# Prompt attention: a wide unit's transposes in one run behind the value products of one unit back, and ScalarE's first copy between its two exponentials

## The chip, the core and the metric

The kernel runs on one NeuronCore of one Trainium2 chip. The metric is device time in microseconds (us). Before the change three runs took 1767.96, 1774.18 and 1785.27 us, a median of 1774.18. The engines are named as the profile names them: PE (TensorE, matrix products and transposes; PEld its weight loads), DVE (VectorE), ACT (ScalarE), POOL (GpSimd) and SP (SyncE, which here issues DMAs). Each runs its own program in order and waits on semaphores that the others raise.

## What is computed

The kernel is one layer of a decoder trunk with three token mixers. The change touches one piece: the attention of the prompt (1024 tokens, 8 heads of width 64 in 2 groups), which has a compressed, a selected and a sliding-window branch.

```python
SEQ = 1024; C_HEADS = 8; C_KV_HEADS = 2; C_DH = 64
SLC_BLK = 64; SLC_TOPN = 16; WINDOW = 512; Q_BLK = 128

def masked_softmax(s, mask):
    s = jnp.where(mask, s.astype(jnp.float32), NEG_INF)
    return jnp.where(mask, jax.nn.softmax(s, axis=-1), 0.0)

# selected branch, per block of queries: up to 16 blocks of 64 keys, which at 1024 tokens is every past block
s = jnp.einsum('btghd,bgtjd->bghtj', qg, ksel) * ATT_SCALE
p = masked_softmax(s, mask)
o = jnp.einsum('bghtj,bgtjd->btghd', p.astype(vsel.dtype), vsel)

# window branch, per block of 128 queries: keys of the last 512 positions
s = jnp.einsum('bnqghd,bnkgd->bghnqk', qb, kb) * ATT_SCALE
p = masked_softmax(s, mask)
o = jnp.einsum('bghnqk,bnkgd->bnqghd', p.astype(vb.dtype), vb)

oc = g3[:, :, 0] * o_cmp + g3[:, :, 1] * o_slc + g3[:, :, 2] * o_win
```

## The kernel before

The program goes through stages one after another: the projections of queries, keys and values, the attention of the prompt (from about 255 to 540 us of the span), the attention of the samples with the output gates' products beside it, and then the two other mixers and the output products. None of the lines that change issues a transfer.

**Units.** The attention of the prompt is a list `AU` of 72 units. For each of 8 blocks `t` of 128 queries there is one unit of the compressed branch (`k` 0, all heads), four of the selected branch (`k` 1) and four of the window branch (`k` 2). Each of the latter takes one head of either group against `n` blocks of 128 keys: `n` is t + 1 for the selected branch and at most 5 for the window branch. `wide(u)` (L224) is true where `n` is over 4. That holds for the 8 units of branches 1 and 2 in each of the last four query blocks, 32 units in all; 28 of them are followed by another wide unit. In a wide unit the scores of the two heads take all four PSUM banks that scores have (0 to 3), so one wide unit's scores can't be computed until both exponentials of the unit ahead have read theirs. A narrow unit takes two, and two units alternate.

**One unit's path.** PE writes the scores (`scores`, L1194, products at L1210 and mask products at L1215). DVE takes the smallest value of each row, for each head apart when the unit is wide (`maxes`, L2209). ACT takes the exponential of each head with that value as its bias (`exps`, L1756), into `PR`, one of two buffers. PE transposes the result block by block (`transposes`, L1225). The 2n blocks go in fills of up to four: a fill is one PSUM bank, and there are just two such banks, bank 4 (`ta`), emptied by ACT (`ta_out`, L1765), and bank 5 (`tv`), emptied by DVE (`tv_out`, L2219). Both empty into `PT`, also two buffers. Fills alternate between the two banks through the whole list (`fills`, L261), so a unit with three fills leaves the next one beginning on the other bank. A bank's next fill waits until its copy is through. Last, PE multiplies by the values (`pv`, L1246), once all fills of that unit are copied. Behind a group of four heads ACT copies the output bank (`o_taken`, L1773), PE turns it back (`turn_back`, L1255), and DVE divides and gates it (`o_out`).

**Order.** Each engine has its own loop, written out by hand. In pass `u`, PE does the scores of u + 1, the first two fills of unit u, the value products of unit u - 1, the other fills of u. DVE does the row minima of u + 1, its copies of u, then outputs. ACT, where u + 1 is wide, does its copy among the first two fills of u, both exponentials of u + 1, its copy among the other fills of u.

Of the kernel before, what the change touches and what calls it, by code (L numbers as in the profile page):

```python
# [220 lines left out]
NU = len(AU)  # L221


def wide(u):  # L224

    return u < NU and AU[u][0] > 0 and AU[u][4] > 4


def score_bank(u, g, c):

    return 2 * g + c // 4 if wide(u) else 2 * (u % 2) + g
# [21 lines left out]
def p_blocks(u):  # L253

    return AU[u][4] * (2 if AU[u][0] else 1)
# [5 lines left out]
def fills(u):  # L261

    nb = p_blocks(u)
    return [((FILLS[u] + f) % 2, range(4 * f, min(4 * f + 4, nb))) for f in range(FILLS[u + 1] - FILLS[u])]


def group_end(u):

    return 0 <= u < NU and AU[u][0] > 0 and AU[u][2] == 3


def layer_program(nc, ctx, a, o):
# [249 lines left out]
    def e(name):  # L522

        if name not in ev:
            ev[name] = sem(name)
        return ev[name]  # L540
# [464 lines left out]
    def _(pe):  # L1005
# [188 lines left out]
        def scores(u):  # L1194
            k, t, hh, k0, n = AU[u]
            if score_users_before(u) >= 0:
                pe.wait_ge(e("p_exp"), EXPS[score_users_before(u) + 1])
            tc = slice(P * t, P * t + P)
            if k == 0:
                bank = ps[:, score_bank(u, 0, 0), :]  # L1200
                for i in range(4):
                    mm(bank[:, P * i:P * i + P], lhsT=QT[:, i, tc], rhs=KCB, start=(i == 0), stop=True, skip_group_check=True)
                last = mm(bank.rearrange("p (h c) -> p h c", c=64), lhsT=IDB, rhs=CMB[:, t, :].unsqueeze(1).to_broadcast([P, 8, 64]),
                          start=False, stop=True, skip_group_check=True)
            else:
                for c in range(0, n, 4):
                    w = min(4, n - c)
                    for g in range(2):
                        gp = slice(64 * g, 64 * g + 64)
                        mm(ps[:, score_bank(u, g, c), 0:P * w], lhsT=QRT[gp, hh, tc],  # L1210
                           rhs=KTT[gp, 1 + k, P * (k0 + c):P * (k0 + c + w)], start=True, stop=True)
                places = ([(0, EDGE)] if k == 2 and n == 5 else []) + [(n - 1, CAUS)]
                for j, mask in places:
                    for g in range(2):
                        last = mm(ps[:, score_bank(u, g, 4 * (j // 4)), P * (j % 4):P * (j % 4) + P], lhsT=IDB, rhs=mask, start=False, stop=True, skip_group_check=True)  # L1215
            last.then_inc(e("scored"), 1)

        def transposes(u, some):
            k, t, hh, k0, n = AU[u]
            for way, blocks in some:  # L1220
                pe.wait_ge(e("p_exp"), EXPS[u] + 1 + (blocks[-1] >= n))
                rg = (ta, tv)[way]
                rg.acquire(pe)
                for i, j in enumerate(blocks):
                    last = nc.tensor.transpose(ps[:, 4 + way, P * i:P * i + P], PR[:, u % 2, P * j:P * j + P], ID)  # L1225
                last.then_inc(rg.full, 1)
# [3 lines left out]
        def pv(u):  # L1230
            k, t, hh, k0, n = AU[u]
            oi = 3 * t + k
            for rg, n_ in ((ta, need[u][0]), (tv, need[u][1])):
                if n_:
                    pe.wait_ge(rg.free, n_)
            if oi >= 2 and hh == 0:
                pe.wait_ge(e("o_used"), oi - 1)
            bank = 6 + oi % 2
            if k == 0:
                for i in range(4):  # L1240
                    last = mm(ps[:, bank, P * i:P * i + P], lhsT=PT[:, u % 2, P * i:P * i + P], rhs=VCB, start=True, stop=True)
            else:
                vc = 384 if k == 1 else 640
                for i in range(n):
                    for g in range(2):
                        last = mm(ps[64 * g:64 * g + 64, bank, P * hh:P * hh + P], lhsT=KV[:, k0 + i, vc + 64 * g:vc + 64 * g + 64],  # L1246
                                  rhs=PT[:, u % 2, P * (g * n + i):P * (g * n + i) + P], start=(i == 0), stop=(i == n - 1))
            last.then_inc(e("pv_done"), 1)

        def turn_back(u):  # L1250

            k, t, hh, k0, n = AU[u]
            pe.wait_ge(ot_taken, ot_before[0] + 2 * t + k)
            for i in range(4):
                last = nc.tensor.transpose(ps[:, 6 + (3 * t + k) % 2, P * i:P * i + P], OTB[:, P * i:P * i + P], ID)  # L1255
            last.then_inc(e("o_turned"), 1)
# [6 lines left out]
        for u in range(NU + 2):  # L1263
            if u + 1 < NU:
                scores(u + 1)
            if u < NU:
                transposes(u, fills(u)[:2])
            if 1 <= u <= NU:
                pv(u - 1)
            if u < NU:  # L1270
                transposes(u, fills(u)[2:])
                need.append((ta.p, tv.p))
                t_done.append((ta.p, tv.p))
            if group_end(u - 2):
                turn_back(u - 2)
# [328 lines left out]
        for m in range(3):  # L1604
            for dp in range(4):
                u = U_BR[4 * m + dp]
# [48 lines left out]
    def _(act):  # L1655
# [82 lines left out]
                st(A(CAUS, CC[:, 1536:1664], CP))  # L1738
                st(A(EDGE, CC[:, 1664:1792], CP))

        def exps(u):
            k, t, hh, k0, n = AU[u]
            act.wait_ge(e("nm_ready"), MINIMA[u] + 1)
            if u >= 2:
                for rg, n_ in ((ta, t_done[u - 2][0]), (tv, t_done[u - 2][1])):
                    if n_:
                        act.wait_ge(rg.full, n_)
            if k == 0:
                st.fire(A(PR[:, u % 2, 0:512], SC, ACT.Exp, scale=-1.0), e("p_exp"))
            else:  # L1750
                for g in range(2):
                    if g and wide(u):
                        act.wait_ge(e("nm_ready"), MINIMA[u] + 2)
                    b = score_bank(u, g, 0)
                    src = ps[:, b:b + 2, :].rearrange("p b c -> p (b c)")[:, 0:P * n]
                    st.fire(A(PR[:, u % 2, P * n * g:P * n * g + P * n], src, ACT.Exp, bias=NM[:, 4 * (u % 2) + g:4 * (u % 2) + g + 1], scale=-1.0,  # L1756
                              accum_out=SM[:, t % 2, 8 * k + 2 * hh + g:8 * k + 2 * hh + g + 1]), e("p_exp"))

        def ta_out(u, some):
            for way, blocks in some:  # L1760
                if way == 0:
                    ta.take(act)
                    if u >= 2:
                        act.wait_ge(e("pv_done"), u - 1)
                    st.fire(A(PT[:, u % 2, P * blocks[0]:P * blocks[-1] + P], ps[:, 4, 0:P * len(blocks)], CP), ta.free)  # L1765

        def o_taken(u):

            k, t, hh, k0, n = AU[u]
            act.wait_ge(e("pv_done"), u + 1)  # L1770
            if 2 * t + k >= 2:
                act.wait_ge(e("o_used"), before_group(3 * t + k))
            st.fire(A(OTB, ps[:, 6 + (3 * t + k) % 2, :], CP), ot_taken)  # L1773

        def before_group(oi):

            return oi if oi % 3 == 2 else oi - 1

        exps(0)
        for u in range(NU + 2):  # L1780
            if group_end(u - 2):
                o_taken(u - 2)
            if u < NU and wide(u + 1):
                ta_out(u, fills(u)[:2])
            if u + 1 < NU:
                exps(u + 1)
            if u < NU:
                ta_out(u, fills(u)[2:] if wide(u + 1) else fills(u))

        dsts = [CMT[:, 0, 0].rearrange("p j m -> p m j"), CMT[:, 1, 0].rearrange("p j m -> p m j"), KST[:, 0:512], KWT]  # L1790
        def keys_out(b, i):
# [860 lines left out]
```

## Time and profile before

| | |
|---|---|
| median of 3 runs | 1774.18 us (1767.96 to 1785.27) |
| the profiled execution, its own time | 1768.32 us |
| its span | 1766.5 us |
| PE busy, share of the span | 1609.8 us, 91% |
| DVE, ACT, POOL busy | 900.7, 562.1, 476.1 us |
| granted TensorE clock, mean | 0.971 |
| attention of the prompt | about 255 to 540 us of the span |
| its part with wide units | about 349 to 540 us |

The timeline rows give a start in us from the beginning of the span, a duration in us, the engine, the line, the operation and the tiles written and read, and how many instructions are merged in the row. Brackets hold the idle time of that engine just ahead and the engine, tile and line that ended it. A matmul on 32-bit data is recorded as two, so 24 of them in a row of L1246 are 12 products. The idle time of an engine that isn't the one waited for costs nothing.

### The profile page before, as it was taken

Reading aid. Unit: us, or ns where it says so; the run is one execution under the profiler, and the core shown is the slowest. Engines: PE = TensorE matmul, PEld = TensorE weight load, DVE = VectorE, ACT = ScalarE, POOL = GpSimd, SP = SyncE. Lnnn points to the kernel's source line nnn. Section 1 sums busy time; section 2 is a strip of 40 time slices with the busy share of each in tenths; the row PEclk is TensorE's granted clock in tenths of the full one; section 3 lists DMA queues with packets and bytes.
Section 4 is the critical chain, followed back from the end, with each engine's and each line's share of the span. In section 5 each row is a group of like instructions: output and inputs, shape, how many; then the busy total and the mean of one; then the engine's idle time right before and its main releaser. Section 6 shows DMA issues by size and latency. Waiting matters only on the chain.

```text
span 1766.5 us, 30522 instructions
## 1 busy us (share of the span) xinstructions
PE 1609.8 (91%) x11996; PEld 1418.5 (80%) x11996; DVE 900.7 (51%) x1431; ACT 562.1 (32%) x1111; POOL 476.1 (27%) x461
## 2 busy tenths in 40 slices
PE   6899988989898899999989998989899998899997
PEld 2798975666666777878879998979888988899997
DVE  1551366666652223332222358776874366457587
ACT  0312125544441223332211234435353468000100
POOL 2012101000002112111122256675764213125500
PEclk9899999999998999999999999989999999999999
DMA  9321120000003434444324311212122111543422
GB/s 302 124 70 49 26 85 1 1 1 1 1 1 91 128 110 124 113 113 116 92 77 144 96 40 46 62 37 62 37 86 70 45 27 49 180 160 133 164 85 84
DMA packets 162433, 142.89 MB, mean 81 GB/s; under 512 B 50902, under 2 KB 152306, under 8 KB 161522
## 3 DMA queue, kind: packets, MB, share of 16 engines
q1 hardware_dynamic: 153298, 127.20, 23.9%
q10 hardware_dynamic: 8992, 13.74, 2.2%
q8 instruction: 95, 1.56, 0.4%
q14 instruction: 48, 0.39, 0.1%
HBM read 115.62 MB, written 29.40 MB: 82 GB/s over the span
## 4 chain that ended last, share of the span: by engine, by line
PE 46%; SPq 6%; DVE 6%; ACT 6%; issue 3%; DMA 2%; POOL 1%; ACTq 0%; DVEq 0%; POOLq 0%
PE ps L1016 37%; SPq L744 2%; SPq L733 2%; PE ps L1498 2%; ACT xq L1934 2%; DMA nvr<-cs 1%; DVE xq L2425 1%; SPq L754 1%; PE ps L1392 1%; PE ps L1493 1%; PE ps L1313 1%; SPq L757 0%; DMA w_raw<-in_w_in 0%; ACT srw L1853 0%; SPq L758 0%
## 5 line engine op out<-in xcount | busy, mean ns | idle before, releaser
L1016 PE MATMUL ps<-w_hi,h_hi 128*128 128x256 f32 x792 | 228.4, 288 | 5.8 <-DVEq L151 2.9
L1016 PE MATMUL ps<-w_lo,h_hi 128*128 128x256 f32 x792 | 223.7, 282 | 0.0
L1016 PE MATMUL ps<-w_hi,h_lo 128*128 128x256 f32 x792 | 223.5, 282 | 0.0
L1016 PE MATMUL ps<-h_hi,w_hi 128*128 128x344 f32 x600 | 199.1, 332 | 5.8 <-POOL w_lo L908 1.8
L1016 PE MATMUL ps<-h_lo,w_hi 128*128 128x344 f32 x600 | 193.3, 322 | 0.0
L1016 PE MATMUL ps<-h_hi,w_lo 128*128 128x344 f32 x600 | 192.9, 321 | 0.0
L1016 PE MATMUL ps<-h_hi,wg_hi 128*128 128x344 f32 x432 | 146.6, 339 | 14.5 <-ACT gate_stage L1807 13.6
L1016 PEld LDWEIGHTS ps<-w_hi,h_hi 128*128 128x128 f32 x792 | 150.9, 191 | 7.9 <-DVEq L151 3.3
L1016 PEld LDWEIGHTS ps<-w_hi,h_lo 128*128 128x128 f32 x792 | 150.8, 190 | 0.0
L1016 PEld LDWEIGHTS ps<-w_lo,h_hi 128*128 128x128 f32 x792 | 150.7, 190 | 0.0
L907 POOL CAST w_hi<-w_raw 128x1024 fp32r<-128x1024 f32 (+1 forms) x48 | 52.4, 1092 | 350.0 <-DMA w_raw<-in_w_in 159.5
L1016 PE MATMUL ps<-h_lo,wg_hi 128*128 128x344 f32 x432 | 140.6, 326 | 0.0
L1016 PE MATMUL ps<-h_hi,wg_lo 128*128 128x344 f32 x432 | 140.3, 325 | 0.0
L1016 PEld LDWEIGHTS ps<-h_hi,w_hi 128*128 128x128 f32 x600 | 114.7, 191 | 9.0 <-issue 3.3
L1016 PEld LDWEIGHTS ps<-h_lo,w_hi 128*128 128x128 f32 x600 | 114.5, 191 | 0.6
L908 POOL TENSOR_TENSOR w_lo<-w_raw,w_hi 128x1024 fp32r<-128x1024 f32 (+1 forms) x48 | 113.6, 2367 | 3.8
L1016 PEld LDWEIGHTS ps<-h_hi,w_lo 128*128 128x128 f32 x600 | 114.3, 190 | 0.0
L918 POOL TENSOR_TENSOR qt<-qt,to 128x512 f32<-128x512 f32 x16 | 20.3, 1267 | 331.5 <-DVE to L2250 331.5
L1016 PEld LDWEIGHTS ps<-h_hi,wg_hi 128*128 128x128 f32 x432 | 83.7, 194 | 30.0 <-ACT gate_stage L1807 15.6
L1756 ACT ACTIVATE pr<-ps,nm 128x640 f32<-128x640 f32 (+7 forms) x128 | 88.5, 697 | 54.0 <-DVE nm L2211 42.5
L1225 PE MATMUL ps<-const_g,pr 128*128 128x128 f32 x560 | 82.0, 279 | 21.0 <-ACT pr L1756 8.3
L1807 ACT ACTIVATE gate_stage<-ps 128x344 f32<-128x344 f32 x54 | 24.7, 457 | 215.2 <-PE ps L1016 212.9
(454 smaller groups left out, 3620.8 us busy)
## 6 DMA issues: line engine op xcount, KB each, us to landing
w_raw<-in_w_in SPq DMA_DIRECT2D x46, 512.0 KB, 5.1
sgm<-gate_spill SPq DMA_DIRECT2D x22, 516.0 KB, 6.4
gate_spill<-gate_stage ACTq DMA_DIRECT2D x54, 172.0 KB, 2.4
w_raw<-in_w_in SPq DMA_DIRECT2D x34, 256.0 KB, 4.6
adw<-in_ada_w SPq DMA_DIRECT2D x8, 1024.0 KB, 11.2
pgc<-in_cache_nsa_kv SPq DMA_DIRECT2D x128, 64.0 KB, 2.4
pg<-in_cache_nsa_kv SPq DMA_DIRECT2D x64, 128.0 KB
w_raw<-in_w_branch SPq DMA_DIRECT2D x12, 512.0 KB, 6.0
```

The source lines that it names most:

```text
L733: i = sp.value_load(KP[0:1, 8 * b + j:8 * b + j + 1], min_val=0, max_val=npool - 1)
L744: sp.dma_start(dst, src).then_inc(pgc_in[b % 2], 16)
L754: sp.dma_start(PG[:, b % 2, j, :], page(j).rearrange("o p c -> p (o c)")[:, 256:512]).then_inc(pg_in[b % 2], 16)
L907: st(nc.gpsimd.tensor_copy(hi[:, k, 0:width], raw))
L908: st.fire(nc.gpsimd.tensor_tensor(lo[:, k, 0:width], raw, hi[:, k, 0:width].bitcast(F32), SUB), half_split)
L918: st(nc.gpsimd.tensor_tensor(d3, d3, TO[:, i % 2, :].rearrange("p (a c) -> p a c", a=4), ADD), e("to_added"))
L1016: last = mm(out, lhsT=l, rhs=r, start=(first and i == 0 and j == 0), stop=(final and i == n - 1 and j == 2), skip_group_check=joint)
L1225: last = nc.tensor.transpose(ps[:, 4 + way, P * i:P * i + P], PR[:, u % 2, P * j:P * j + P], ID)
L1498: mm(place, lhsT=x, rhs=x, start=True, stop=True)
L1756: st.fire(A(PR[:, u % 2, P * n * g:P * n * g + P * n], src, ACT.Exp, bias=NM[:, 4 * (u % 2) + g:4 * (u % 2) + g + 1], scale=-1.0, accum_ou ...
L1807: st(A(GST[:, s], ps[:, 1, 0:CH], ACT.Tanh, scale=0.5), gate_free)
L1934: st(A(XQ[:, qq % 2, i if i < 7 else i + 1, :], DD[:, kk % ND], ACT.Exp), e("d_exp"))
```

## The change

On PE a wide unit's fills all come in one run, after the value products of the unit ahead. On ACT, in a pass where unit u and unit u + 1 are both wide (`early`, 28 passes), the copy of ACT's first fill of u moves from ahead of the two exponentials of u + 1 to between them, and its other copies of u stand behind, as before. DVE's program is the same. No instruction is added or taken away.

```diff
         for u in range(NU + 2):
             if u + 1 < NU:
                 scores(u + 1)
-            if u < NU:
+            if u < NU and not wide(u):
                 transposes(u, fills(u)[:2])
             if 1 <= u <= NU:
                 pv(u - 1)
             if u < NU:
-                transposes(u, fills(u)[2:])
+                transposes(u, fills(u) if wide(u) else fills(u)[2:])
...
-        def exps(u):
+        def exps(u, between=None):
...
                 for g in range(2):
+                    if g and between is not None:
+                        ta_out(between, [f for f in fills(between) if f[0] == 0][:1])
...
         for u in range(NU + 2):
             if group_end(u - 2):
                 o_taken(u - 2)
-            if u < NU and wide(u + 1):
+            early = wide(u) and wide(u + 1)
+            if u < NU and wide(u + 1) and not early:
                 ta_out(u, fills(u)[:2])
             if u + 1 < NU:
-                exps(u + 1)
+                exps(u + 1, u if early else None)
             if u < NU:
-                ta_out(u, fills(u)[2:] if wide(u + 1) else fills(u))
+                ta_out(u, [f for f in fills(u) if f[0] == 0][1:] if early else fills(u)[2:] if wide(u + 1) else fills(u))
```

On PE, in the sixth block of queries (t = 5), between two units of the window branch, `kt,qrt` rows are scores, `edge_bf` and `caus_bf` rows are masks, `const_g,pr` rows are transposes and `pt,kv` rows are value products:

```order
 L1210 MATMUL ps<-kt,qrt 128x512 x2
 L1210 MATMUL ps<-kt,qrt 128x128 x2
 L1215 MATMUL ps<-edge_bf,id_bf 128x128 x2
 L1215 MATMUL ps<-caus_bf,id_bf 128x128 x2
-L1225 MATMUL ps<-const_g,pr 128x128 x8
 L1246 MATMUL ps<-pt,kv 64x128 x12
-L1225 MATMUL ps<-const_g,pr 128x128 x4
+L1225 MATMUL ps<-const_g,pr 128x128 x12
 L1210 MATMUL ps<-kt,qrt 128x512 x2
```

The eight transposes that stood between the masks and the value products now stand behind those products, with the rest of their unit, directly ahead of the next scores.

On ACT, over the window units of the same block of queries, `pr,sm` rows are exponentials, `pt` rows copies of a fill and `otb` rows copies of an output bank. Before:

```order
L1756 ACTIVATE pr,sm<-ps,nm 128x640 x2
L1765 ACTIVATE pt<-ps 128x512
L1756 ACTIVATE pr,sm<-ps,nm 128x640 x2
L1765 ACTIVATE pt<-ps 128x256
L1773 ACTIVATE otb<-ps 128x512
L1765 ACTIVATE pt<-ps 128x512
L1756 ACTIVATE pr,sm<-ps,nm 128x640 x2
```

And of the changed kernel, whose line numbers are two higher:

```order
L1758 ACTIVATE pr,sm<-ps,nm 128x640
L1767 ACTIVATE pt<-ps 128x512
L1758 ACTIVATE pr,sm<-ps,nm 128x640 x2
L1767 ACTIVATE pt<-ps 128x512
L1758 ACTIVATE pr,sm<-ps,nm 128x640
L1767 ACTIVATE pt<-ps 128x256
L1775 ACTIVATE otb<-ps 128x512
L1758 ACTIVATE pr,sm<-ps,nm 128x640
L1767 ACTIVATE pt<-ps 128x512
L1758 ACTIVATE pr,sm<-ps,nm 128x640 x2
```

The first copy of a unit has moved from ahead of a pair of exponentials into it; a second copy, where ACT has one, stays behind the pair.

## Rows read from the trace of the kernel before

**Rows 1.** Page, parts 1 and 2: busy us; granted clock in 40 slices, tenths.
```profile
PE 1609.8 (91%) x11996; PEld 1418.5 (80%) x11996; DVE 900.7 (51%) x1431; ACT 562.1 (32%) x1111; POOL 476.1 (27%) x461
...
PEclk9899999999998999999999999989999999999999
```

**Rows 2.** Table by stretch: wide units, all engines' busy us, clock, DMA.
```profile
core 0: us, PE busy (x) PEld busy (x) DVE busy (x) ACT busy (x) POOL busy (x), PEclk, DMA share, GB/s
349.00:540.00 191.00, 168.31 (x1640) 122.65 (x1638) 116.42 (x183) 93.19 (x201) 11.41 (x9) 0.99 0.01 1
```

**Rows 3.** Waits from 349 to 540 us: waiter, awaited, total us, times, longest.
```profile
PEld ps L1210 <- ACT pr L1756: 14.7, 22, 2.6
PEld ps L1225 <- ACT pr L1756: 14.1, 25, 2.3
...
PE ps L1225 <- DVE pt L2219: 7.1, 7, 2.1
```

**Rows 4.** Timeline of PE, two window units: start us, us.
```profile
420.23 1.04 PE L1225 MATMUL ps<-const_g,pr 128*128 128x128 f32 x8
...
423.51 1.35 PE L1210 MATMUL ps<-kt,qrt 64*128 64x512 f32 x8 [0.15 <-ACT pr L1756]
...
425.03 1.04 PE L1225 MATMUL ps<-const_g,pr 128*128 128x128 f32 x8
426.00 1.53 PE L1246 MATMUL ps<-pt,kv 128*64 128x128 f32 x24
427.46 0.44 PE L1225 MATMUL ps<-const_g,pr 128*128 128x128 f32 x2
427.87 1.35 PE L1210 MATMUL ps<-kt,qrt 64*128 64x512 f32 x8
```

**Rows 5.** Timeline of DVE, the same two units.
```profile
420.43 1.55 DVE L2209 TENSOR_REDUCE nm<-ps 128x1 f32<-128x640 f32 x2 [2.22 <-PE ps L1215]
...
425.23 1.55 DVE L2209 TENSOR_REDUCE nm<-ps 128x1 f32<-128x640 f32 x2 [1.14 <-PE ps L1215]
...
429.59 1.55 DVE L2209 TENSOR_REDUCE nm<-ps 128x1 f32<-128x640 f32 x2 [2.21 <-PE ps L1215]
```

**Rows 6.** Timeline of ACT, the same two units.
```profile
421.31 0.60 ACT L1765 ACTIVATE pt<-ps 128x512 f32<-128x512 f32 x1 [1.99 <-PE ps L1225]
421.81 0.79 ACT L1756 ACTIVATE pr<-ps,nm 128x640 f32<-128x640 f32 x1
...
425.67 0.60 ACT L1765 ACTIVATE pt<-ps 128x512 f32<-128x512 f32 x1 [2.21 <-PE ps L1225]
426.16 0.79 ACT L1756 ACTIVATE pr<-ps,nm 128x640 f32<-128x640 f32 x1
...
426.93 0.80 ACT L1756 ACTIVATE pr<-ps,nm 128x640 f32<-128x640 f32 x1
```

**Rows 7.** Timeline of DVE and ACT, a selected unit of eight blocks.
```profile
506.08 2.36 DVE L2209 TENSOR_REDUCE nm<-ps 128x1 f32<-128x1024 f32 x2
...
507.33 1.11 ACT L1756 ACTIVATE pr<-ps,nm 128x1024 f32<-128x1024 f32 x1 [0.96 <-DVE nm L2209]
```

**Rows 8.** Timeline of PE, the last two units.
```profile
535.93 1.31 PE L1246 MATMUL ps<-pt,kv 128*64 128x128 f32 x20
537.17 0.44 PE L1225 MATMUL ps<-const_g,pr 128*128 128x128 f32 x2
538.22 1.31 PE L1246 MATMUL ps<-pt,kv 128*64 128x128 f32 x20 [0.61 <-DVE pt L2219]
```

**Rows 9.** Timeline of PE, scores of two selected units of eight blocks.
```profile
495.05 3.52 PE L1210 MATMUL ps<-kt,qrt 64*128 64x512 f32 x8 [2.00 <-ACT pr L1756]
...
509.74 1.99 PE L1210 MATMUL ps<-kt,qrt 64*128 64x512 f32 x8
```

**Rows 10.** Table by stretch, 495 to 500 us, as rows 2.
```profile
495.00:500.00 5.00, 4.95 (x22) 2.50 (x23) 1.00 (x1) 1.08 (x2) 0.00 (x0) 0.66 0.00 0
```

## The prediction

> **What bounds the kernel now.** I read the page first. PE is busy for 91% of the span and its clock is granted at nine or ten tenths in nearly every slice [rows 1]. A share over the whole span says nothing of the stage that changes, so I read that stage by itself. From 349 to 540 us, where the wide units lie, PE is busy for 168.31 of 191 us, so it waits for some 23, and the clock is 0.99 [rows 2]. The DMA engines are 0.01 busy there, so no transfer runs under this stage that could hide a longer stage or a shorter one. Whatever the stage gains or loses I pass on to the end in full.
>
> The list of waits says what PE waits for: the exponentials, ahead of the scores (14.7 us in 22 waits) and ahead of transposes (14.1 us in 25, a part of them the same time), and DVE's copies (7.1 us in 7) [rows 3]. PE is thus nearly full, yet it is held once per unit by ACT's second exponential. That makes a loop: scores, row minima on DVE, two exponentials on ACT, next scores. What counts is the length of this loop, and what ACT does between the minima and the end of the second exponential.
>
> The timelines of two window units show it. I count from the start of DVE's minima.
>
> - First kind, ACT gets the first fill. Minima start at 425.23 [rows 5]. ACT's copy starts at +0.44, the first exponential at +0.93, the second at +1.70 [rows 6], the next scores at +2.64 [rows 4], the next minima at +4.36 [rows 5].
> - Second kind, ACT gets the second fill. Minima at 420.43, copy at +0.88, first exponential at +1.38, next scores at +3.08, next minima at +4.80 [rows 4 to 6].
>
> Kinds alternate, as a window unit has three fills. The reader is to see what the copy costs. Before the first exponential can start, the first head's minimum must be there. A pair of minima takes 1.55, a half of it 0.78. In a unit where ACT did wait for a minimum, the exponential began 1.25 after minima of 2.36 had started, so 0.07 behind their half [rows 7]. So +0.85 is the earliest for a window unit. In the first kind the copy lies almost wholly under the minimum: the exponential starts at +0.93. In the second kind it costs 0.53.
>
> **The change, step by step.** Nothing is added or removed, so the whole effect is order.
>
> *Transposes behind the value products, on PE.* Ten value products take 1.24, from 535.93 to 537.17 [rows 8]. The first transpose began 0.20 ahead of the minima (425.03 against 425.23 [rows 4, 5]), so it now begins at -0.20 + 1.24 = +1.04. From the start of the transposes to ACT's copy of the first fill took 0.64 (425.03 to 425.67), and of the second fill 1.08 (420.23 to 421.31) [rows 4, 6]. So ACT can copy at +1.68 in the first kind and at +2.12 in the second.
>
> *The copy between the exponentials, on ACT.* The first exponential starts at +0.85 and the next instruction of ACT 0.77 later (426.16 to 426.93 [rows 6]), at +1.62. The copy waits for its fill, to +1.68 or +2.12. It holds ACT for 0.49 (425.67 to 426.16 [rows 6]). The second exponential is queued behind it, so it starts at +2.17 or +2.61. From there to the scores it takes 0.94 (426.93 to 427.87), and from the scores to the next minima 1.72 (427.87 to 429.59) [rows 4 to 6]. Next minima at +4.83 in the first kind and +5.27 in the second. Against 4.36 and 4.80 that is **+0.47 per unit in both kinds**. What is gained ahead of the first exponential (0.08 or 0.53) is less than the copy and its wait cost between the two (0.55 or 0.99).
>
> *Longer units.* With eight blocks the first exponential starts at +1.25 and lasts 1.11 [rows 7], to +2.36. Sixteen products last 1.98 at the same rate, so the first fill is ready at -0.20 + 1.98 + 0.64 = +2.42. Again the copy comes just behind the first exponential, and again its 0.49 lies on the path. I take +0.47 for all 28 passes: **28 x 0.47 = 13.2**.
>
> *Moved along, and hidden.* The third fill waits for the first one's bank. In the first kind that is free at about +1.68 + 0.60 = +2.28, and two more transposes end ahead of the scores at +3.11. In the second kind DVE copies the first fill even earlier against scores at +3.55. That wait costs nothing as long as the loop on ACT is the longer one. PE's own work in a window unit is 1.52 of scores, 0.97 + 0.24 of transposes and 1.24 of products [rows 4, 8], 3.97 of 4.83, so it is. A unit's last copy on ACT now runs under the next scores' 1.52, as it did.
>
> *The end of the stage.* Nothing follows the last unit. There two things that were covered now show. The value products of the unit ahead must wait for that unit's last copy, which eight transposes of the last unit used to cover. The same wait stood before only ahead of the last products: 537.17 to 538.22 is 1.05, less 0.24 of transposes, 0.8 [rows 8]. And the last unit's third fill waits for its bank: 0.64 + 0.60 less 0.97 of transposes, 0.3, say 0.4 with the signal. **+1.2**.
>
> *Where I only have bounds.* A window unit just behind a longer one has products of up to 1.98 under minima of 1.55, so its copy is later by up to 0.7: up to six passes, at most +4. In units where DVE is late with its outputs, the copy costs less, at worst nothing: about four, at most -2. I take **+0.6** for both.
>
> The sum is 13.2 + 1.2 + 0.6 = **15.0 us**. On the profiled execution's own 1768.3 that is 1783.3. This execution lies 5.9 below the median of 1774.2, on which it would be 1789.2. As the three runs lie 17 apart, I put **1787**.
>
> *The clock.* At 495.05 the scores came 2.00 after PE fell idle, and took 3.52 against 1.99 for the same shape at 509.74 [rows 9]; the granted clock of that stretch was 0.66, so part of it ran at 1.2 GHz [rows 10]. One drop costs 1.5. The many waits below 1 us left the rest of the stage at 2.4 GHz, since the mean is 0.99 with 23 us of waiting [rows 2]. My new waits are of that small kind, so the sum has no drop in it. The Trainium skill (TensorE: Matmul & The Clock Gate, "A second HAM failure mode: psum-queue depth-cycling") says otherwise: PE idling briefly between groups of matmuls, while it cycles through PSUM banks, is enough to make the clock swing between half and full. By it a drop would be added in many passes, up to 28 x 1.5 = 42 us; the trace of this stage so far does not bear that out.
>
> **The rivals.**
>
> *The clock falls more often.* PE's waiting grows from 23 us to some 38. Drops once more per query block, four at 1.5, make +21: 1789 to 1795. For it speaks the drop behind the 2.00 wait [rows 9, 10]; against it 0.99 over the stage [rows 2]. This is the mechanism that the skill's section names, in small.
>
> *Not slower: PE ends last, not ACT.* If a unit's length were PE's own work, a copy between two exponentials would cost nothing, and the run of transposes, whose exponentials are long done by the time the products are through, would take away PE's waits for DVE's copies ahead of them, 7.1 us [rows 3]: 1761 on the profiled execution, 1767 on the median. For it speaks that PE is busy for 168 of 191 us [rows 2]. It decides at one point: PE's work in a unit must be longer than the loop over ACT. In a window unit it is 3.97 against 4.83, so 0.86 is missing, and the scores that wait for the second exponential in 22 cases [rows 3] say the same.
>
> *Half the loss.* Where something else in a unit is late, such as a DVE copy that PE waited for (7.1 us in 7 waits [rows 3]), the new waits fall into old ones. If that is so for half of the passes, +7: 1775 to 1781.
>
> **How the numbers follow.** I give the forecast (+10 to +18) 0.62, the clock 0.17, half the loss 0.14, the gain 0.05, and 0.02 to what I haven't thought of. 1% is about what a measurement of this kernel can tell from no change; it is 17.7 us here. The forecast lies just below it, and about three tenths of its weight may be measured above. With the clock's case that makes slower 0.36, same 0.58, faster 0.06. The range takes in half the loss at its lower end and the clock's case, and a high run, at its upper: 1774 to 1802.
>
> **What would show it.** Right: the wide stretch grows from 191 to about 206 us while everything behind it keeps its length. In a window unit, the ACT row of the copy stands between two L1758 rows, starts at once or 0.5 us behind the first, and the next minima follow 4.8 or 5.3 us behind the last. The waits of L1225 for copies grow, and those of the scores for exponentials stay. Wrong: passes of 4.4 and 4.8 as now (the copy found its time), passes over 5.5 (a bank or a value product waits where I have it hidden), or a granted clock below 0.95 in the stage.

## The result and the profile after

The changed kernel takes 1793.13 us, the median of four runs (1785.54 to 1795.51), against 1771.07 for four runs of the kernel before. The ratio is 1.0106 with a 95% interval of 1.0072 to 1.0139, which is +18.8 us (12.8 to 24.6). Its profiled execution has a span of 1789.9 us against 1766.5.

By the page of the profile, against [rows 1], the numbers of instructions are the same, the busy times are the same within 1% (PE 1619.4 us, before 1609.8), and the mean granted clock is 0.970 against 0.971. No engine has more to do.

The stage is found by its first and last instructions on PE: the scores of the compressed unit of the fifth query block and the last turn back. Timeline of PE, before and in the changed kernel (start, duration in us):

```profile
351.29 1.16 PE L1202 MATMUL ps<-kcb,qt 128*128 128x128 f32 x8
...
540.22 0.66 PE L1255 MATMUL ps<-const_g,otb 128*128 128x128 f32 x4 [0.69 <-ACT otb L1773]
```
```profile
353.85 1.16 PE L1202 MATMUL ps<-kcb,qt 128*128 128x128 f32 x8
...
560.44 0.66 PE L1255 MATMUL ps<-const_g,otb 128*128 128x128 f32 x4 [0.69 <-ACT otb L1775]
```

The two starts are 188.9 us apart before and 206.6 in the changed kernel. So the stage grew by 17.7. Of the other 5.7 us that the spans differ by, 2.6 lie ahead of the stage and 3.1 behind it, where the programs are the same. The table by stretch over just this stage, before and after (columns as in [rows 2]):

```profile
351.29:540.22 188.93, 166.02 (x1615) 120.86 (x1613) 114.20 (x180) 92.89 (x201) 10.14 (x8) 0.99 0.01 1
```
```profile
353.85:560.44 206.59, 171.30 (x1615) 122.20 (x1613) 116.17 (x180) 93.84 (x201) 10.17 (x8) 0.99 0.01 1
```

PE's waiting grew from 22.9 to 35.3 us. The other 5.3 us are recorded as busy, with as many instructions; a matmul's end is modelled in the profile, so I read no more into them. The clock stayed at 0.99.

The waits in the stage (351 to 562 us; waiter, awaited, total us, times, longest), against [rows 3]:

```profile
PEld ps L1210 <- ACT pr L1758: 15.9, 23, 2.2
...
PE ps L1225 <- DVE pt L2222: 11.1, 16, 2.1
...
PE ps L1225 <- ACT pt L1767: 10.1, 17, 2.3
```

The waits of the scores for the exponentials stay about as long (15.9 us against 14.7). PE waits longer for copies ahead of a fill: 11.1 us in 16 waits for DVE's against 7.1 in 7, and 10.1 in 17 for ACT's, where before there was this:

```profile
PE ps L1225 <- ACT pt L1765: 1.5, 3, 0.6
```

Where the loop got longer is seen in one pass of each kind. DVE's, ACT's and PE's timelines of two window units, the first with ACT's first fill, the second with ACT's second one:

```profile
380.37 1.56 DVE L2212 TENSOR_REDUCE nm<-ps 128x1 f32<-128x640 f32 x2 [1.86 <-PE ps L1215]
...
385.34 1.56 DVE L2212 TENSOR_REDUCE nm<-ps 128x1 f32<-128x640 f32 x2 [2.01 <-PE ps L1215]
...
390.75 1.56 DVE L2212 TENSOR_REDUCE nm<-ps 128x1 f32<-128x640 f32 x2 [1.87 <-PE ps L1215]
```
```profile
381.23 0.79 ACT L1758 ACTIVATE pr<-ps,nm 128x640 f32<-128x640 f32 x1 [2.63 <-DVE nm L2212]
...
382.20 0.60 ACT L1767 ACTIVATE pt<-ps 128x512 f32<-128x512 f32 x1
382.69 0.79 ACT L1758 ACTIVATE pr<-ps,nm 128x640 f32<-128x640 f32 x1
...
386.20 0.79 ACT L1758 ACTIVATE pr<-ps,nm 128x640 f32<-128x640 f32 x1 [2.36 <-DVE nm L2212]
...
387.61 0.60 ACT L1767 ACTIVATE pt<-ps 128x512 f32<-128x512 f32 x1 [0.52 <-PE ps L1225]
388.10 0.79 ACT L1758 ACTIVATE pr<-ps,nm 128x640 f32<-128x640 f32 x1
```
```profile
380.06 0.28 PE L1215 MATMUL ps<-caus_bf,id_bf 128*128 128x128 bf16 x2
380.26 1.07 PEld L1246 LDWEIGHTS ps<-pt,kv 128*64 128x64 f32 x20
380.26 1.31 PE L1246 MATMUL ps<-pt,kv 128*64 128x128 f32 x20
...
381.50 0.86 PEld L1225 LDWEIGHTS ps<-const_g,pr 128*128 128x128 f32 x8 [0.17 <-issue]
381.50 1.09 PE L1225 MATMUL ps<-const_g,pr 128*128 128x128 f32 x8
...
382.94 0.41 PE L1225 MATMUL ps<-const_g,pr 128*128 128x128 f32 x2 [0.34 <-ACT pt L1767]
...
383.62 1.35 PE L1210 MATMUL ps<-kt,qrt 64*128 64x512 f32 x8 [0.28 <-ACT pr L1758]
```

The first pass counts from 380.37: first exponential +0.86, transposes +1.13, copy +1.83, second exponential +2.32, scores +3.25, next minima +4.97. The second counts from 385.34: exponential +0.86, copy +2.27 after 0.52 of waiting, second exponential +2.76, next minima +5.41. Before, these passes took 4.36 and 4.80 [rows 4, 5]: **+0.61 in both kinds**. PE's new waits ahead of the third fill don't set this length: in the first pass the scores at 383.62 come behind that fill and still wait for the exponential, by 0.28.

### The profile page after: what moved, and what is told of

Same layout as the page of the kernel before. It is cut to its first block, busy times and chain, and to the rows that moved or that the text cites. A ratio compares the mean times of both kernels' runs of the same rounds, so it can differ in the third digit from the quotient of the medians.

```text
span 1789.9 us, 30522 instructions
## 1 busy us (share of the span) xinstructions
PE 1619.4 (90%) x11996; PEld 1422.8 (79%) x11996; DVE 905.7 (51%) x1431; ACT 563.1 (31%) x1111; POOL 475.0 (27%) x461
## 4 chain that ended last, share of the span: by engine, by line
PE 46%; SPq 6%; DVE 6%; ACT 5%; issue 3%; DMA 2%; POOL 1%; ACTq 0%; DVEq 0%; POOLq 0%
PE ps L1016 37%; SPq L744 2%; SPq L733 2%; ACT xq L1937 2%; PE ps L1498 2%; DMA nvr<-cs 1%; SPq L754 1%; DVE xq L2428 1%; PE ps L1392 1%; PE ps L1493 1%; PE ps L1313 1%; SPq L757 0%; PE ps L1587 0%; DMA w_raw<-in_w_in 0%; DVE ab L2411 0%
## 5 line engine op out<-in xcount | busy, mean ns | idle before, releaser
L1225 PE MATMUL ps<-const_g,pr 128*128 128x128 f32 x560 | 84.2, 284 | 31.6 <-ACT pt L1767 12.8
L1225 PEld LDWEIGHTS ps<-const_g,pr 128*128 128x128 f32 x560 | 61.1, 143 | 46.7 <-ACT pr L1758 24.5
```

## The experiments

Two theories stood against each other. The first is that of the prediction: a unit is as long as the loop over ACT (scores, minima, exponential, copy, exponential), and only what delays the second exponential counts. The second: the run of transposes on two banks, or PE's order as such, makes the loss. "Stage" below is the stretch between the two PE instructions named above, in the profiled execution. The column behind it counts how often the granted clock of the trace went from 2.4 to 1.2 GHz in it; I estimate one fall at about 1.5 us (3.52 against 1.99 [rows 9]). The passes are those of window units in the fifth query block, from minima to minima, where no other block is named.

| kernel | ratio to before (95%) | us over before | stage, us | falls of the clock in it | passes of the two kinds, us |
|---|---|---|---|---|---|
| before | | | 188.9 | 1 | 4.36, 4.80 |
| changed | 1.0106 (1.0072 to 1.0139) | +18.8 | 206.6 | 1 | 4.97, 5.41 |
| PE's half alone | 1.0212 (1.0177 to 1.0248) | +37.5 | 226.0 | 4 | 5.74, 6.19 |
| ACT's half alone | 1.0057 (1.0030 to 1.0084) | +10.1 | 196.6 | 2 | 4.78, 4.78 |
| changed, more between | 1.0210 (1.0182 to 1.0239) | +37.2 | 222.2 | 4 | 5.49, 5.92 |
| changed, more behind | 1.0095 (1.0070 to 1.0121) | +16.8 | 206.6 | 1 | 4.97, 5.41 |
| before, second kind late | 0.9973 (0.9952 to 0.9993) | -4.8 | 187.8 | 2 | 4.36, 4.36 |
| changed, copies behind | 1.0123 (1.0069 to 1.0177) | +21.8 | 212.1 | 4 | 5.20, 4.73 (5.22 in the sixth block) |

**PE's half alone.** On the kernel before:

```diff
-            if u < NU:
+            if u < NU and not wide(u):
                 transposes(u, fills(u)[:2])
...
-                transposes(u, fills(u)[2:])
+                transposes(u, fills(u) if wide(u) else fills(u)[2:])
```

> PE's half of the change alone: a wide unit's transposes run behind the value products, ACT copies ahead of both exponentials as before. Theory of the loop over ACT: the copy now waits for transposes that begin 1.14 us behind the minima (439.34 to 440.48 in the changed kernel) and is ready at +1.83 or +2.27; two exponentials follow it, so the next minima come at about +5.75 and +6.19 against 4.36 and 4.80 before: +1.39 a pass, 28 passes give 39, less some units that are late for other reasons: +33 us over before (28 to 39), more than the whole change. Rival, that the run of transposes on two banks costs the time whatever ACT does: the same +19 as the whole change.

+37.5 us, twice the loss of the whole change. Its timelines of DVE and ACT show the first exponential behind a copy that comes 2.27 us after the minima in the first of these passes, which is of the second kind, and passes of 6.19 and 5.74 where 6.19 and 5.75 were forecast:

```profile
375.30 1.56 DVE L2209 TENSOR_REDUCE nm<-ps 128x1 f32<-128x640 f32 x2 [2.14 <-PE ps L1215]
...
381.49 1.56 DVE L2209 TENSOR_REDUCE nm<-ps 128x1 f32<-128x640 f32 x2 [2.64 <-PE ps L1215]
...
387.23 1.56 DVE L2209 TENSOR_REDUCE nm<-ps 128x1 f32<-128x640 f32 x2 [2.79 <-PE ps L1215]
```
```profile
377.57 0.60 ACT L1765 ACTIVATE pt<-ps 128x512 f32<-128x512 f32 x1 [3.65 <-PE ps L1225]
378.06 0.79 ACT L1756 ACTIVATE pr<-ps,nm 128x640 f32<-128x640 f32 x1
```

The rival's +19 is out: with PE's order the same as in the changed kernel, ACT's order alone moves the stage by another 19.4 us, or about 15 without the three more falls of the clock that are told next. PE's move is the loss, and the copy's move between the exponentials gives back about half of it.

Here the clock does fall. Timeline of PE, and table by stretch:

```profile
391.70 1.72 PE L1210 MATMUL ps<-kt,qrt 64*128 64x512 f32 x8 [1.39 <-ACT pr L1756]
...
393.89 2.29 PE L1246 MATMUL ps<-pt,kv 128*64 128x128 f32 x20
...
399.01 1.35 PE L1210 MATMUL ps<-kt,qrt 64*128 64x512 f32 x8 [0.61 <-ACT pr L1756]
```
```profile
390.00:395.00 5.00, 3.61 (x24) 2.36 (x26) 1.42 (x3) 2.13 (x6) 0.00 (x0) 0.75 0.01 3
```

The same products take 2.29 instead of 1.31, and the pass 7.31 from scores to scores, where the pass of the same kind ahead of it took 5.74. The clock falls four times in this stage against once in the kernel before. Three more at 1.5 are an estimated 4.5 us, about what the stage grew beyond the forecast: 37.1 less 4.5 is 32.6 against 33.

**ACT's half alone.** The changed kernel with PE's order of before:

```diff
-            if u < NU and not wide(u):
+            if u < NU:
                 transposes(u, fills(u)[:2])
...
-                transposes(u, fills(u) if wide(u) else fills(u)[2:])
+                transposes(u, fills(u)[2:])
```

> ACT's half alone: the first copy between the two exponentials, PE's order as before. Theory of the loop: the fill is ready long before, the first exponential starts at +0.85, the copy at +1.62, the second exponential at +2.11, the next minima at +4.77 in both kinds: +0.41 on the first kind (4.36 before), -0.03 on the second (4.80), about 14 x 0.41 = 6, a little more in units of six to eight blocks: +6 to +8 us over before. Rival, that PE's run of transposes alone makes the loss: 0. Rival, that the place of the copy alone makes it: +19.

+10.1 us by the ratio (5.3 to 14.9), 7.6 by the stage, with one more fall of the clock in it; without that fall about 6, as forecast. Both kinds take 4.78, from minima to minima on DVE:

```profile
381.47 1.56 DVE L2212 TENSOR_REDUCE nm<-ps 128x1 f32<-128x640 f32 x2 [1.60 <-PE ps L1215]
...
386.25 1.55 DVE L2212 TENSOR_REDUCE nm<-ps 128x1 f32<-128x640 f32 x2 [2.63 <-PE ps L1215]
...
391.03 1.56 DVE L2212 TENSOR_REDUCE nm<-ps 128x1 f32<-128x640 f32 x2 [1.60 <-PE ps L1215]
```

So the first kind loses 0.42 and the second nothing. The halves don't add: one costs 37.5, the other 10.1, both together 18.8.

**More between, more behind.** The changed kernel with one more copy of 512 columns on ACT in each of the 28 passes, to a tile that nothing reads, either directly behind the copy between the exponentials or at the end of the pass:

```diff
                         ta_out(between, [f for f in fills(between) if f[0] == 0][:1])
+                        A(IDLE[:, u % 2], CC[:, 0:512], CP)
```
```diff
                 ta_out(u, [f for f in fills(u) if f[0] == 0][1:] if early else fills(u)[2:] if wide(u + 1) else fills(u))
+                if early:
+                    A(IDLE[:, u % 2], CC[:, 0:512], CP)
```

> The changed kernel with one more ACT copy (512 columns, to a tile that nothing reads) directly behind the copy between the exponentials, in 28 passes. Theory of the loop: every 0.5 us there lengthens the pass: +13 to +15 us over the changed kernel, +32 over before. Rival, that PE ends last or that the banks hold it: no more than the changed kernel, +19 over before.

> The changed kernel with the same extra ACT copy at the end of the pass, behind both exponentials and the other copies. Theory of the loop: there it runs under the next scores and minima: the same time as the changed kernel, +19 over before. Rival, that ACT's load as such or its port counts: as much as between the exponentials, +32.

Between, it took +37.2 over before, 18 more than the changed kernel, so more than the 13 to 15 forecast; the stage grew by 15.6, of which three more falls of the clock are about 4.5. The 11 that are left are less than 28 x 0.52 = 14.6: most passes took the 0.52, some nothing. Behind, +16.8, and the stage is 206.6, the changed kernel's own length. ACT's timeline and DVE's minima with more between:

```profile
382.69 0.62 ACT L1755 ACTIVATE idle<-const_c 128x512 bf16<-128x512 f32 x1
383.21 0.79 ACT L1760 ACTIVATE pr<-ps,nm 128x640 f32<-128x640 f32 x1
```
```profile
380.37 1.55 DVE L2214 TENSOR_REDUCE nm<-ps 128x1 f32<-128x640 f32 x2 [2.39 <-PE ps L1216]
...
385.86 1.56 DVE L2214 TENSOR_REDUCE nm<-ps 128x1 f32<-128x640 f32 x2 [2.53 <-PE ps L1216]
```

The second exponential starts at 383.21 where the changed kernel has 382.69, and the pass takes 5.49 instead of 4.97, 0.52 more both times. With more behind, the extra copy runs under the next scores, which start at 382.18, and the pass keeps its 4.97:

```profile
382.27 0.64 ACT L1794 ACTIVATE idle<-const_c 128x512 bf16<-128x512 f32 x1
```
```profile
378.92 1.56 DVE L2215 TENSOR_REDUCE nm<-ps 128x1 f32<-128x640 f32 x2 [1.87 <-PE ps L1216]
...
383.89 1.56 DVE L2215 TENSOR_REDUCE nm<-ps 128x1 f32<-128x640 f32 x2 [2.01 <-PE ps L1216]
```

The same instruction on the same engine costs its full 0.52 in such a pass in one place and nothing in the other. This shows the loop over ACT: if PE or a bank ended later than the second exponential there, 0.52 ahead of that exponential would not have come out in full.

**Before, second kind late.** If the loop is right, the kernel before has something to gain: in the second kind its copy costs 0.53 ahead of the first exponential. Where that copy is a unit's second fill of three, it can go behind both exponentials:

```diff
+            late = wide(u) and wide(u + 1) and len(fills(u)) == 3 and fills(u)[0][0] == 1
-            if u < NU and wide(u + 1):
+            if u < NU and wide(u + 1) and not late:
                 ta_out(u, fills(u)[:2])
...
-                ta_out(u, fills(u)[2:] if wide(u + 1) else fills(u))
+                ta_out(u, fills(u)[2:] if wide(u + 1) and not late else fills(u))
```

> The kernel before, with one edit: where both units are wide and ACT's only copy is a unit's second fill of three, that copy goes behind both exponentials of the next unit; everything else as before. Theory of the loop: the first exponential then starts at +0.85 in place of +1.38, which is worth 0.5 us in a pass where nothing else ends later; the third fill is not on ACT's bank there, and the value products that need the copy come a whole pass later. Two or three passes of each query block can use it, the others are held by the output copy or by DVE: -3 to -5 us against before, 0.2 to 0.3%. Rival, that PE's full program ends last there: 0.

Faster than both the kernel before and the changed one: 0.9973 of before (0.9952 to 0.9993), -4.8 us. Three passes in a row now take 4.36 on DVE:

```profile
376.02 1.55 DVE L2210 TENSOR_REDUCE nm<-ps 128x1 f32<-128x640 f32 x2 [2.02 <-PE ps L1215]
...
380.38 1.56 DVE L2210 TENSOR_REDUCE nm<-ps 128x1 f32<-128x640 f32 x2 [1.18 <-PE ps L1215]
...
384.74 1.56 DVE L2210 TENSOR_REDUCE nm<-ps 128x1 f32<-128x640 f32 x2 [2.21 <-PE ps L1215]
...
389.10 1.55 DVE L2210 TENSOR_REDUCE nm<-ps 128x1 f32<-128x640 f32 x2 [1.19 <-PE ps L1215]
```

In the trace six passes got shorter by 0.2 to 0.4, 2.2 us together. The stage as a whole is 1.1 shorter, with one more fall of the clock in it. So the gain is there, and by the trace it is below the 3 to 5 of the forecast and nearer to the small end of the interval (1.2 to 8.5) than to 4.8.

**Changed, copies behind.** The changed kernel with all of ACT's copies of these passes behind both exponentials:

```diff
-                exps(u + 1, u if early else None)
+                exps(u + 1)
...
-                ta_out(u, [f for f in fills(u) if f[0] == 0][1:] if early else fills(u)[2:] if wide(u + 1) else fills(u))
+                ta_out(u, fills(u)[2:] if wide(u + 1) and not early else fills(u))
```

> The changed kernel, but in the 28 passes all of ACT's copies stand behind both exponentials. Theory of the loop: without a copy ahead of the second exponential the scores could come at +2.56; in the second kind, where DVE copies the first fill, PE ends its third fill by about +2.9, so the pass gets shorter than before by 0.2 to 0.3 (4.5 to 4.6); in the first kind the third fill waits for ACT's copy at +2.4 to +3.0, so the wait moves to the bank and the pass takes 5.1; units of four fills lose 1 to 1.5. In sum about as much as the changed kernel, +15 to +20 over before, from other passes. Rival, that the run of transposes behind the products costs every pass its 0.6 whatever ACT does: both kinds at 5.0 and 5.4 as in the changed kernel.

+21.8 us, with other passes than in the changed kernel. In the first kind the wait has moved to the bank. PE's timeline, of a pass of 5.21 from scores to scores:

```profile
438.90 0.41 PE L1225 MATMUL ps<-const_g,pr 128*128 128x128 f32 x2 [0.70 <-ACT pt L1767]
439.24 1.35 PE L1210 MATMUL ps<-kt,qrt 64*128 64x512 f32 x8
```

In the second kind a pass came down to 4.73, below the 4.80 and 5.41 of the two kernels, which excludes the rival, by which every pass had to lose its 0.6. DVE's timeline of it:

```profile
387.29 1.56 DVE L2212 TENSOR_REDUCE nm<-ps 128x1 f32<-128x640 f32 x2 [2.25 <-PE ps L1215]
...
392.02 1.56 DVE L2212 TENSOR_REDUCE nm<-ps 128x1 f32<-128x640 f32 x2 [1.18 <-PE ps L1215]
```

The forecast 4.5 to 4.6 was not reached: PE's third fill starts at 389.96, behind a wait of 0.44 for DVE's copy, and the scores follow it at 390.30 (+3.01, forecast +2.9). In the sixth query block the second-kind pass takes 5.22, as the turn back too stands ahead of its scores. The bank is thus a limit close behind the loop. Of the 5.5 us that this stage is longer than the changed kernel's, three more falls of the clock are about 4.5.

## Why the prediction was right, and by how much it was off

**The direction and the loop.** The forecast was +15 (1787), and 1793.13 came, +18.8, in the range of 1774 to 1802. The range is wide, so that alone would say little; the passes say more, 4.97 and 5.41 where 4.83 and 5.27 were worked out. That such a window pass is as long as its loop over ACT, and that the copy costs what it delays the second exponential, is shown by the two dummy copies and by PE's half alone.

**The term that was too small** is the loss per pass, 0.47 where 0.61 was measured. The start of the transposes was taken from a row of before that had another neighbour. I let the products start where the transposes had started, 0.11 behind the last mask product. They start 0.20 behind it (380.06 to 380.26 above), so the transposes begin at +1.13 and not at +1.04, and ACT's copy comes 0.70 behind them where I had 0.64. The rows of before with the weight loads show that this is one link:

```profile
424.92 0.28 PE L1215 MATMUL ps<-caus_bf,id_bf 128*128 128x128 bf16 x2
424.98 0.86 PEld L1225 LDWEIGHTS ps<-const_g,pr 128*128 128x128 f32 x8
```

Before, the first weight load of the transposes stood 0.06 behind the last mask product, 0.05 ahead of the transposes' own row. Now the first weight load behind the masks is that of the products, 0.20 behind. From the transposes' first weight load to ACT's copy it takes 0.69 before (424.98 to 425.67) and 0.70 now (381.50 to 382.20). So the missing 0.14 is the later weight load; why it comes later is not shown.

**The sum against the stage.** The stretch from the minima of the first wide unit to those of the last holds 27 of the 28 passes. It took 175.9 us before and takes 192.1 now: 16.2 more, or 0.60 a pass on average, where the sum had 13.2 + 0.6. From there to the last turn back it is 7.8 before and 9.25 now, 1.5 more where 1.2 was put. Together that is the 17.7 of the stage against 15.0.

**The first exponential** came at +0.86 (forecast +0.85), ACT's 0.49 for the copy and 0.94 to the scores held (382.20 to 382.69, and 382.69 to 383.62). **The third fill** was hidden in the window units, as said: it starts at 382.94 and the scores come at 383.62, still waiting for the exponential. **The end of the stage** has the two waits that were named, PE's products of the unit ahead waiting for ACT's copy and the third fill waiting for its bank:

```profile
554.65 1.31 PE L1246 MATMUL ps<-pt,kv 128*64 128x128 f32 x20 [0.55 <-ACT pt L1767]
...
557.42 0.41 PE L1225 MATMUL ps<-const_g,pr 128*128 128x128 f32 x2 [0.44 <-DVE pt L2222]
```

**The longer units** were put at the same 0.47 over ACT, as their copy's 0.49 "lies on the path". In two window passes behind units of eight blocks it does not. There the scores come at once behind PE's transposes, which had waited 0.34 for their bank, and 0.55 after the exponential had ended in the second of them:

```profile
537.28 1.16 PE L1225 MATMUL ps<-const_g,pr 128*128 128x128 f32 x8 [0.34 <-ACT pt L1767]
538.37 1.35 PE L1210 MATMUL ps<-kt,qrt 64*128 64x512 f32 x8
```

PE with its bank ends last in these two. They lost 0.62 and 0.63 all the same, and more between added 0.43 and 0.10 to them where other passes took 0.52. That their loss is close to the 0.61 of the others is luck.

**The uneven units** were put at +0.6 net and came out slightly below nothing, as 27 x 0.61 would be 16.5. Window passes lost between 0.52 and 1.04, the most behind units of six to eight blocks, whose longer products stand ahead of the transposes; selected passes lost between nothing, as the second bound had it, and 1.14. Passes of 5.6 to 6.1, which the prediction had named as a sign of being wrong, did come in window units behind longer ones. It had priced these passes itself, by the longer products, so the sign was drawn too widely.

**The clock** fell once in either stage, at 495 us before and at 471 us in the changed kernel, the latter behind a wait of 1.95 us for a copy of DVE's, so it has next to no part in the difference. That it stayed up elsewhere because the waits were below 1 us was read too simply. PE has 8 waits above 1 us in the stage before, and this one, at 370 us, was not followed by a fall; the scores behind it take their 1.35:

```profile
370.31 1.35 PE L1210 MATMUL ps<-kt,qrt 64*128 64x512 f32 x8 [2.33 <-ACT pr L1756]
```

The changed kernel has 9 such waits and one fall, PE's half alone 21 and four, the kernel with the copies behind 12 and four. No run here shows what decides which wait is followed by a fall.

**The rivals.** The clock's more frequent fall did not come in the changed kernel: one fall as before, 0.99 over the stage. So the Trainium skill's section (TensorE: Matmul & The Clock Gate, "A second HAM failure mode: psum-queue depth-cycling"), by which frequent short idling between groups of matmuls makes the clock swing, does not describe the changed kernel, whose waits are mostly below 1 us. Something of the kind does come in the three kernels with the longest stages, with four falls each. The gain is refuted by the dummy copies, and the half loss by the passes: of the window passes none stayed at its old length, and the mean loss is 0.60.

**The chances.** I held a loss within 1% likelier (0.58) than one above (0.36). The measured 1.06% lies just above that bound, and its interval reaches to both sides of it. The missing 0.14 per pass decides: 4 us are 0.2%.

**What stays open.** The stage explains 17.7 of the 23.4 us between the two profiled spans. The rest lies where both programs are the same. The kernel with more behind has the same stage and a span of 1782.7, 7.2 less than the changed kernel, so single executions scatter by that much outside this stage. The scatter goes with the granted clock: that span has a mean of 0.974 where the changed kernel's has 0.970. In 17 executions of the kernel before, the four with 0.964 or 0.965 took 1777 to 1783 us and the three with 0.972 took 1765 to 1768. Why the clock differs between executions is not shown.

## What to carry to other kernels

When an engine's queue holds the two halves of a loop, an instruction that is put between them costs its full time plus its wait, as long as nothing else ends later; ask first whether what it waits for is ready by then. Before moving work behind other work on a nearly full engine, lay out one pass of the loop in time from the rows: here each pass came out to 0.14 us. A move on one engine can need a second one on another: PE's half alone cost 37.5 us, and the second move won back about half of that. It does not follow that the pair is worth having: the one kernel that gained moved only a copy of ACT's, out of the loop.

## What the hardware did that I had not expected

A change of neighbour on PE has a price that the rows of the old order don't show. The first weight load of products stands 0.20 behind the last mask product, where that of transposes stood 0.06 behind it. It is 0.14 us per pass here, almost a third of what I forecast for the whole pass.

PE's clock fell after a wait of 1.39 us in one pass (0.75 in 390 to 395 us of PE's half alone), and did not fall after one of 2.33 in the kernel before. With 35 us of waiting in 207, the changed kernel's stage had one fall, as before with 23 in 189; the stage of PE's half alone, 226 us long with the same instructions on PE, had four.
